# Up-projection of a decoder step: seven-product chunks from the third chunk on, and the place of the bias tables

**Profile.** The page is one execution under the profiler, slowest core; times in us unless marked ns, Lnnn a source line. Parts: engine busy times, 40 slices in busy tenths (PEclk is TensorE's granted clock), DMA queues, the critical chain, the costliest instruction groups (busy, mean ns, idle before and its releaser), DMA issues.

```text
span 1386.0 us, 31515 instructions
## 1 busy us (share of the span) xinstructions
PE 1318.6 (95%) x11707; PEld 1223.7 (88%) x11707; DVE 711.2 (51%) x1629; ACT 555.4 (40%) x1081; POOL 663.6 (48%) x519
## 2 busy tenths in 40 slices
PE   6999999999989999998989987989999999999888
PEld 6899999999979988986766656979999999999788
DVE  5487776101242246787699122276777773001454
ACT  3355555211252343337755420164455552111541
POOL 4355555454465655322456523644455554554632
PEclk9999999999989999999999997999999999999999
DMA  6496667866355636532199997344566669664211
GB/s 244 81 262 220 229 238 245 311 219 210 103 190 165 179 113 210 176 94 61 55 319 332 349 313 249 117 139 146 204 229 238 223 229 333 227 215 144 77 63 41
DMA packets 89025, 270.09 MB, mean 195 GB/s; under 512 B 28257, under 2 KB 28642, under 8 KB 88648
## 3 DMA queue, kind: packets, MB, share of 16 engines
q1 hardware_dynamic: 81160, 253.24, 53.9%
q0 software_dynamic: 6656, 12.60, 3.0%
q10 hardware_dynamic: 1088, 2.62, 1.6%
HBM read 259.78 MB, written 109.10 MB: 266 GB/s over the span
## 4 chain that ended last, share of the span: by engine, by line
PE 80%; DMA 7%; POOL 4%; DVE 3%; issue 3%; ACT 2%; SPq 1%; ACTq 0%; DVEq 0%; POOLq 0%
PE bank L2027 13%; PE bank L2031 13%; PE bank L2029 13%; PE bank L2096 8%; PE bank L2095 8%; PE bank L2097 8%; DMA cache_a_ring<-in_cache_a 6%; POOL w_rest L689 3%; PE bank L2641 2%; PE bank L2119 2%; PE bank L2121 1%; DMA w_raw<-in_w_wi 1%; PE bank L2120 1%; PE bank L2421 1%; PE bank L2437 1%
## 5 line engine op out<-in xcount | busy, mean ns | idle before, releaser
L689 POOL TENSOR_TENSOR w_rest<-w_raw,w_high 128x1024 fp32r<-128x1024 f32 (+2 forms) x95 | 262.7, 2766 | 363.1 <-ACT w_high L890 360.2
L890 ACT ACTIVATE w_high<-w_raw 128x1024 fp32r<-128x1024 f32 (+2 forms) x95 | 112.3, 1183 | 448.4 <-PE bank L2031 421.5
L757 POOL TENSOR_TENSOR w_operands<-w_raw,w_operands 128x512 fp32r<-128x512 f32 x128 | 173.9, 1365 | 172.8 <-ACT w_operands L934 145.7
L2027 PE MATMUL bank<-x_high,w_high 128*128 128x272 f32 x784 | 166.5, 294 | 12.6 <-DVE x_rest L1293 8.9
L2031 PE MATMUL bank<-x_high,w_rest 128*128 128x272 f32 x784 | 163.4, 290 | 0.0
L2029 PE MATMUL bank<-x_rest,w_high 128*128 128x272 f32 x784 | 163.2, 290 | 0.0
L2027 PEld LDWEIGHTS bank<-x_high,w_high 128*128 128x128 f32 x784 | 124.1, 190 | 20.3 <-POOL w_rest L689 11.0
L2027 PE MATMUL bank<-hidden_high,w_high 128*128 128x272 f32 x616 | 127.7, 288 | 0.0
L2031 PE MATMUL bank<-hidden_high,w_rest 128*128 128x272 f32 x616 | 127.5, 288 | 0.0
L2029 PE MATMUL bank<-hidden_rest,w_high 128*128 128x272 f32 x616 | 127.0, 288 | 0.0
L2029 PEld LDWEIGHTS bank<-x_rest,w_high 128*128 128x128 f32 x784 | 124.6, 191 | 0.0
(11 more groups left out here) (382 smaller groups left out, 3229.4 us busy)
## 6 DMA issues: line engine op xcount, KB each, us to landing
out_a_sample<-in_cache_a SPq DMA_DIRECT2D x73, 1344.0 KB
w_raw<-in_w_wi SPq DMA_DIRECT2D x88, 512.0 KB, 4.0
cache_a_ring<-in_cache_a SPq DMA_DIRECT2D x112, 384.0 KB, 6.2
w_raw<-in_w_wo SPq DMA_DIRECT2D x32, 704.0 KB, 5.9
w_raw<-in_w_w_in SPq DMA_DIRECT2D x26, 512.0 KB, 4.6
kv_b_pages<-in_cache_b POOLq DMA_DIRECT2D x96, 64.0 KB, 5.1
w_raw<-in_w_gate SPq DMA_DIRECT2D x8, 640.0 KB, 3.8
bias_toeplitz<-rev_bias POOLq DMA_DIRECT2D x32, 128.0 KB, 2.6
```

Of the source, the lines that this page charges most:

```text
L689: nc.gpsimd.tensor_tensor(rest_part(u0, i, j)[:, 0:tiles, :], RAW[:, slot, 0:tiles, :], high_part(u0, i, j)[:, 0:tiles, :].bitcast(F32), A ...
L757: out = nc.gpsimd.tensor_tensor(low, w_operand(w, i, d, o), high.bitcast(F32), ALU.subtract)
L890: nc.scalar.activation(high_part(u0, i, j)[:, 0:tiles, :], RAW[:, slot, 0:tiles, :], ACT.Copy).then_inc(S["hi_ready"], 1)
L2027: mm(banks[n][:, 0:HALF], wh, xh[n], start=start, stop=False)
```

**Old kernel.**

- median of 3 runs: 1383.97 us (1383.24 to 1386.51)
- profiled execution, its own time: 1387.93 us
- its span: 1386.0 us
- granted clock, mean: 0.981
- TensorE matmul busy: 1318.6 us (95%)
- VectorE busy: 711.2 us (51%)
- GpSimd busy: 663.6 us (48%)
- ScalarE busy: 555.4 us (40%)
- chain that ended last: TensorE 80%, DMA 7%, GpSimd 4%, VectorE 3%

**Reference program.**

```python
def swiglu(x, wi, wo):
    gate, up = jnp.split(x @ wi, 2, axis=-1)
    return (jax.nn.silu(gate) * up) @ wo

def pre_mix(x, g, b, wi, wo):
    return layer_norm(ALPHA * x + 0.5 * swiglu(x, wi, wo), g, b)
# x: 544 x 1024, wi: 1024 x (2 * 2816), wo: 2816 x 1024
bias_a = rel_bias[:, :N_HEADS_A]          # looked up by t5_bucket(distance), added to the logits
```

**Patch.** In the first up stage the seven-product form covers chunks 2 to 19 instead of 4 to 19; the second up stage keeps 4 to 19. So the first stage has six chunks behind its loop of twelve instead of four. The bias tables are made between the two units of chunk 1 (units 2 and 3), in banks 0 to 3. The split weights of units 0 to 3 lie in swapped places, and the operands' places are shifted by two, so that the first two operands fit in the places that unit 2 leaves and the next two in those of unit 3. The copies of the tables, the token rests and the first weight sums are ordered anew on VectorE, and the high parts and stores on ScalarE.

```diff
@@ places and bounds
+        def split_slot(u0, i, j):
+            return (u0 + j + (isinstance(i, int) and u0 + 4 * i + j < 4)) % 2
-            return WH3[:, 0] if is_third(u0, i, j) else WH[:, (u0 + j) % 2]
+            return WH3[:, 0] if is_third(u0, i, j) else WH[:, split_slot(u0, i, j)]
...
-        SEVEN_FROM, SEVEN_TO = 4, 20
-        SEVEN_N0 = (1, 2 + SEVEN_TO - SEVEN_FROM)
-        SEVEN_LOOPS = (SEVEN_TO - SEVEN_FROM) // 4 - 1
+        SEVEN_FROM, SEVEN_TO = (2, 4), 20
+        SEVEN_N0 = (1, 2 + SEVEN_TO - SEVEN_FROM[0])
+        SEVEN_LOOPS = 3
+        SEVEN_SHIFT = (2, 0)
+        SEVEN_TAIL = tuple(SEVEN_TO - f - 4 * SEVEN_LOOPS for f in SEVEN_FROM)
...
-            return REGIONS[(3 * d + o) % 4]
+            return REGIONS[(3 * d + o + SEVEN_SHIFT[w]) % 4]
@@ ScalarE, first stage
                 silu(0, 0)
-                high(u0, 0, 4, 8)
-                high(u0, 0, 5, 8)
-                silu(0, 1)
-                x_high(1)
-                x_high(0)
-                high(u0, 1, 2, 8)
-                high(u0, 1, 3, 8)
-                silu(1, 0)
                 if which == 0:
-                    act.wait_ge(S["rev_in"], 1)
-                    store_bias(0)
-                x_high(2)
-                x_high(3)
-                if which == 0:
-                    store_bias(1)
-                act.wait_ge(S["unit_used"], u0 + 7)
-                silu(1, 1)
+                    x_high(1)
+                    x_high(0)
...
+                act.wait_ge(S["unit_used"], u0 + 2 * SEVEN_FROM[which] - 1)
+                silu(*divmod(SEVEN_FROM[which] - 1, 2))
                 op_high(0, 0, 0)
                 op_high(0, 0, 1)
                 if which == 0:
+                    x_high(2)
+                    x_high(3)
+                    act.wait_ge(S["rev_in"], 1)
+                    store_bias(0)
+                    store_bias(1)
+                act.wait_ge(S["unit_used"], u0 + 2 * SEVEN_FROM[which])
+                op_high(0, 0, 2)
+                if which == 0:
                     store_bias(2)
-                act.wait_ge(S["unit_used"], u0 + 8)
-                op_high(0, 0, 2)
                 op_high(0, 0, 3)
                 if which == 0:
                     store_bias(3)
@@ VectorE
-                    if d == 3:
+                    if last or d == 3 and not isinstance(i, int):
                         hidden_rest(i, d)
...
                 hidden(0, 0)
-                hidden(0, 1)
                 if which == 0:
+                    dve.wait_ge(S["silu_done"], SEVEN_FROM[0])
+                    weight_sum_three(0, 0)
+                    weight_sums_two_one(0, 0)
+                    for t in (1, 0):
+                        token_rest(which, t)
                     keep_tables()
-                for t in (1, 0):
-                    token_rest(which, t)
-                hidden(1, 0)
-                for t in (2, 3):
-                    token_rest(which, t)
-                dve.wait_ge(S["silu_done"], KF * which + SEVEN_FROM)
-                weight_sum_three(0, 0)
-                weight_sums_two_one(0, 0)
-                op_rest(0, 0, 1)
-                hidden(1, 1)
+                    op_rest(0, 0, 1)
+                    for t in (2, 3):
+                        token_rest(which, t)
+                    hidden(0, 1)
...
@@ TensorE
-                        if tables and s == 1:
-                            pe.wait_ge(S["tables_out"], 1)
...
-                            if tables and j == 0:
+                            if tables and j == 2:
                                 bias_tables()
...
-                pair(0, ready=0 if which == 0 else None)
-                pair(1, tables=which == 0)
-                pe.wait_ge(S["h_done"], KF * which + SEVEN_FROM - 1)
+                if which == 0:
+                    pair(0, ready=0, tables=True)
+                    pe.wait_ge(S["tables_out"], 1)
+                else:
+                    pair(0)
+                    pair(1)
+                pe.wait_ge(S["h_done"], KF * which + SEVEN_FROM[which] - 1)
                 pe.wait_ge(S["t_part"], 8 * which + 8)
...
-                for d in range(4):
+                for d in range(SEVEN_TAIL[which]):
                     seven(SEVEN_LOOPS, d)
@@ bias_tables: banks 6, 7, 4, 5 become 2, 3, 0, 1
-                pe.wait_ge(S["h_done"], 2)
-                mm(BANK[6][0:16, :], RELC[:], TP[:, 0:512], start=True, stop=True)
+                pe.wait_ge(S["h_done"], 1)
+                mm(BANK[2][0:16, :], RELC[:], TP[:, 0:512], start=True, stop=True)
...
```

More of the change, by code:

```diff
@@ L327, in is_third @@
             return isinstance(i, int) and u0 + 4 * i + j in THIRD
+        def split_slot(u0, i, j):
+            return (u0 + j + (isinstance(i, int) and u0 + 4 * i + j < 4)) % 2
         def high_part(u0, i, j):
-            return WH3[:, 0] if is_third(u0, i, j) else WH[:, (u0 + j) % 2]
+            return WH3[:, 0] if is_third(u0, i, j) else WH[:, split_slot(u0, i, j)]
         def rest_part(u0, i, j):
-            return WL3[:, 0] if is_third(u0, i, j) else WL[:, (u0 + j) % 2]
+            return WL3[:, 0] if is_third(u0, i, j) else WL[:, split_slot(u0, i, j)]
         def raw_slot(u0, j):
@@ L349, in build_program @@
         STAGE_WI = (FIRST["wi1"], FIRST["wi2"])
-        SEVEN_FROM, SEVEN_TO = 4, 20
-        SEVEN_N0 = (1, 2 + SEVEN_TO - SEVEN_FROM)
-        SEVEN_LOOPS = (SEVEN_TO - SEVEN_FROM) // 4 - 1
+        SEVEN_FROM, SEVEN_TO = (2, 4), 20
[3 more added lines that the diff above has]
+        SEVEN_TAIL = tuple(SEVEN_TO - f - 4 * SEVEN_LOOPS for f in SEVEN_FROM)
         REGIONS = (0, 2, 1, 3)
         def chunk_at(w, i, d):
-            return i * 4 + (SEVEN_FROM + d)
+            return i * 4 + (SEVEN_FROM[w] + d)
         def seven_at(w, i, d, per=1, plus=0):
@@ L367, in region @@
         def region(w, i, d, o):
-            return REGIONS[(3 * d + o) % 4]
+            return REGIONS[(3 * d + o + SEVEN_SHIFT[w]) % 4]
         def raw_of(w, i, d, e):
-            unit = STAGE_WI[w] + 2 * (SEVEN_FROM + d) + e
+            unit = STAGE_WI[w] + 2 * (SEVEN_FROM[w] + d) + e
             return unit % RAW_SLOTS, i * 32 + 16 * (unit // RAW_SLOTS + 1)
@@ L389, in wait_product @@
             if o == 6:
-                eng.wait_ge(S["unit_used"], i * 8 + (STAGE_WI[w] + 2 * (SEVEN_FROM + d) + 2))
+                eng.wait_ge(S["unit_used"], i * 8 + (STAGE_WI[w] + 2 * (SEVEN_FROM[w] + d) + 2))
             else:
@@ L400, in wait_rest @@
             if o in (4, 6):
-                eng.wait_ge(S["lo_ready"], i * 8 + (STAGE_WI[w] + 2 * (SEVEN_FROM + d) + o // 2 - 1))
+                eng.wait_ge(S["lo_ready"], i * 8 + (STAGE_WI[w] + 2 * (SEVEN_FROM[w] + d) + o // 2 - 1))
             elif o in (1, 3, 5):
@@ L419, in wait_high @@
             if o == 6:
-                eng.wait_ge(S["hi_ready"], i * 8 + (STAGE_WI[w] + 2 * (SEVEN_FROM + d) + 2))
+                eng.wait_ge(S["hi_ready"], i * 8 + (STAGE_WI[w] + 2 * (SEVEN_FROM[w] + d) + 2))
             else:
@@ L770, in up_rests @@
                 name = ("wi1", "wi2")[w]
-                for u in range(4 * w, 2 * SEVEN_FROM):
+                for u in range(4 * w, 2 * SEVEN_FROM[w]):
                     rest(name, u // 4, u % 4)
@@ L777, in up_rests @@
                         seven(w, i, d)
-                for d in range(4):
+                for d in range(SEVEN_TAIL[w]):
                     seven(w, SEVEN_LOOPS, d)
-                wait_product(pool, w, SEVEN_LOOPS, 3, 4)
+                wait_product(pool, w, SEVEN_LOOPS, SEVEN_TAIL[w] - 1, 4)
                 for j in range(4):
@@ L981, in silu @@
                         last = nc.scalar.activation(half(SG, s, n), BANK[4 * s + n][:, 0:HALF], ACT.Silu)
-                        if n == 0 and 2 * i + s == SEVEN_FROM - 1:
+                        if n == 0 and 2 * i + s == SEVEN_FROM[which] - 1:
                             last.then_inc(S["first_sb"], 2)
@@ L992, in up_stage @@
                 silu(0, 0)
-                high(u0, 0, 4, 8)
-                high(u0, 0, 5, 8)
-                silu(0, 1)
-                x_high(1)
-                x_high(0)
-                high(u0, 1, 2, 8)
-                high(u0, 1, 3, 8)
-                silu(1, 0)
-                if which == 0:
-                    act.wait_ge(S["rev_in"], 1)
-                    store_bias(0)
-                x_high(2)
-                x_high(3)
-                if which == 0:
-                    store_bias(1)
-                act.wait_ge(S["unit_used"], u0 + 7)
-                silu(1, 1)
+                if which == 0:
+                    x_high(1)
+                    x_high(0)
+                else:
+                    high(u0, 0, 4, 8)
+                    high(u0, 0, 5, 8)
+                    silu(0, 1)
+                    x_high(1)
+                    x_high(0)
+                    high(u0, 1, 2, 8)
+                    high(u0, 1, 3, 8)
+                    silu(1, 0)
+                    x_high(2)
```

(57 more changed lines are left out.)

**Forecast.** The prediction took TensorE, which never waits around the change, as the bound. From 1384.0 us it took 3.1 us for fewer matmuls and added 0.2 us, giving 1381.1 us, range 1378.8 to 1384.4.

**After the run.** Run time stayed within half a per cent, up by 0.41%.

The change makes the kernel slower: 1392.15 us (median of 21 runs, 1383.32 to 1397.95) against 1385.78 us before (21 runs, 1380.00 to 1391.41), a ratio of 1.0041 with a 95% interval of 1.0025 to 1.0057.

A forecast was written before the change was run, and what follows sets the result against it.

The forecast's parts named there:

- Two chunks in the new form save 3.1 us: First up stage, chunks 2 and 3: 84 instead of 96 matmuls each, 1.5 to 1.65 us saved per chunk, 3.1 in all.
- The tables cost the same in their new place, and VectorE has its sums, copies and token rests done before TensorE asks: Inside the second chunk: tables still cost 5.4 us; VectorE is done at about 43.6 us, 0.8 us before TensorE asks.
- The start of the form costs nothing: Seam after the second chunk's second unit, ending at 44.4 us: it should cost nothing, but its slack is small.
- The loads meet the stores, which costs 0 to 1 us: Fifth chunk's loads meet the reversed table's stores near the first seven-product chunk: 0 to 1 us allowed, 0.2 in the sum.
- The outcome that the prediction held against its own, 1388 us: TensorE stands 2 us at the seam and 2 us for a load, lower clock adds 3 us; slower was given 0.08.

**Why the prediction was wrong.**

The main cause of the loss is the place of the bias table's four stores against the start of the seven-product form. They hold the DMA engines for 26 us (2.62 MB at 102 GB/s), and loads issued behind them wait. Before, the first store was issued at 56.55 us and TensorE ended its last plain unit at 68.4, so the stores were through some 15 us into the form; after, they were issued from 39.13 us on and the form begins at 44.3, so they are through only 21 us into it. The last weights of the form's third chunk are asked for 7 to 9 us into it (75.4 us before, 53.2 after), and VectorE could have used them 10 us later (85.5 and 63.3); they landed at 87.5 before and at 71.1 after. These runs show it, each beside the kernel before in the same series:

- as changed, 1392.2 us (1385.8 before);
- the changed kernel with its stores cut to a sixteenth of their bytes, 1383.5 us (1386.7 before);
- the changed kernel with all its bytes, but the last two stores issued behind those loads, 1383.8 us (1385.4 before);
- the kernel before, with nothing changed but its stores issued as late against the form, 1393.5 us (1386.7 before).

The steps of the prediction, one by one. The stretch meant here runs from the end of TensorE's third unit to the last gated product of chunk 19.

- **Two chunks in the new form save 3.1 us.** Right: with the stores cut to a sixteenth in both kernels, the changed one is 2.9 us shorter over the stretch. The chunk itself was read a little low, as 10.4 us from 162 matmuls in 20 us; in the profile after, the last gated products of two chunks in a row start at 233.37 and 243.90 us, 10.53 us apart, against 12.02 us for two plain units: 1.5 us saved per chunk, the lower of the two values that the prediction had.
- **The tables cost the same in their new place, and VectorE has its sums, copies and token rests done before TensorE asks.** Right: the last token rest ends at 43.4 us (forecast 43.6), and TensorE begins the form at 44.1 without a wait.
- **The start of the form costs nothing.** Wrong, by 1.6 us of idle, through an engine that the argument left out. It counted VectorE's work and not the time in which ScalarE issues stores. The third and fourth store took 4.9 us to issue, and ScalarE's first copy of a product came at 49.43 us instead of about 45.8 (1.5 us into the form, as in the runs in which no issue held it). With the last store alone issued some 6 us later against the form, its issue took 0.31 us, and that idle time was gone.
- **The loads meet the stores, which costs 0 to 1 us.** This is the step that failed most. The conflict was named, but sized by the 1.27 us for which ScalarE had waited before. The size that mattered was the load's own time: before, the chain already had one that took 12.0 us from issue to landing, where the median load of these weights takes 4.2 us; there was no slack left for stores that end 6 us later in the form. After, it took 17.8 us, TensorE was idle for 4.7 us, and ran at 1.2 instead of 2.4 GHz for some microseconds behind it, 2.5 us more. Together 7.2 us instead of 0.2.
- **The outcome that the prediction held against its own, 1388 us: both come late, TensorE is idle for 2 us at the start of the form and 2 us for a load, and the lower clock costs 3 us more.** It named both waits and the clock behind them, and was nearly right in size (7 us against the 8.8 measured: 1.6, 4.7 and 2.5), but was given a chance of 0.08. It started from 1384.0 us, the median of three runs; 21 runs gave 1385.8, and 1385.8 - 3.1 + 8.8 = 1391.5 us is close to the 1392.2 measured.

The Trainium skill, SBUF — State Buffer, section "Door 1: The DMA port swizzle", states that a transfer which touches partitions 0 to 15 alone reaches 4 of 16 ports and measures 104 GB/s there. The trace agrees: the table lies in 16 partitions and its stores ran at 102 GB/s, with the DMA engines 94% busy. Loads into 128 partitions ran at up to 416 GB/s in the same trace. At that rate the bytes of the stores would be through in some 6 us instead of 26 (an estimate), so the bytes alone would have misled.

**What to carry to other kernels.**

A transfer that is off the critical path has a place in the queue all the same: when the start of a stage is moved, list what is in flight at that moment, how long it will hold the DMA engines (bytes by the rate that its own rows show), and which loads are issued behind it. Size a contested load by its time from issue to landing against the time until it is needed, not by how long an engine happened to wait for it. Issue bulk stores behind the loads that are needed first, one at a time: that gave back the whole loss here. To issue them from an engine that has nothing urgent to do should also keep a long issue from delaying urgent work, but wasn't tried.

**What the runs showed of the hardware.**

- Loads from one engine's queue and stores from another's were served in the order of their issue. In the changed kernel loads were issued at 51.97 and 53.21 us, behind four stores of 640 KB; their queue moved no packet up to 64 us, while the stores had the DMA engines 94% busy, and the second landed at 71.1. With the last store issued between two loads, the order of the transfers was three stores, load, store, load. The kernel before has it too: a load issued at 60.14 us, behind two stores and ahead of the other two, moved at 70 to 72 us, between them. The Trainium skill, DMA: Bandwidth & Descriptors, section "Queues, rings and completion order", states that each DMA engine goes round robin between its queues, a packet at a time. By that rule packets of the loads would have gone between those of the stores from 52 us on; the traces show none, and they decide here.
- Issuing a store of 640 KB took 0.31 to 0.46 us in most cases, 0.7 and 1.1 us in two, but 4.5 us as the fourth in the changed kernel, and 4.35 and 4.57 us for the second and the fourth in the kernel before with its stores late; while an issue lasts, ScalarE's next activation waits. The second store of the changed kernel, as close behind the first, was issued in 0.46 us, and with the stores cut to a sixteenth no issue was held (0.82 and 0.78 us for each pair). The loads' issuing engine, SyncE, was held too: the load at 53.21 us took 3.50 us to issue. What decides it, how much the queue holds and what else is in flight, wasn't measured.
- TensorE's idle time of 3.08 us at 67 to 70 us in the changed kernel was followed by a granted clock of 0.50 (mean 0.68 from 68 to 76 us), and so was one of 2.8 us in the kernel with its last store later; the idle time of 1.60 us at 50 us was not (1.00 in that window and the next). The lower clock also came without idle time, at 36 to 38 us behind the bias tables in one of seven profiles.
